# Reading the page numbers of a paged cache between the key transfers, and moving the value steps to later levels

## What was changed

The reads of the value quarters' page numbers move: `ids_ahead` is shared by all calls, and behind the issue of each key quarter n from 10 to 31 its engine reads the numbers of quarter n + 26, so that quarters 36 to 57 have theirs before the keys end; 58 to 63 read theirs when their turn comes. In the lanes, the scan gets one more (empty) step at its end, HGRN2's level 0 is made in two steps (four of its jobs, then two) and carries no value steps; the softmax's transposition stands beside its first half. Levels 0 (second half) to 3 have four value steps each, levels 4 and 5 five, level 6 six. The unit steps move with them, and the square of the scan's gated output goes from the scan's end to level 4.

```diff
@@ -313,7 +313,7 @@
         mp_stat = m(3, 16)
 
         NPG = 4
-        AHEAD = 12
+        AHEAD = 11
         NPV = 6
         pages = carve(WS, 0, NPV, 4, 2 * P)
         ms_s = carve(WS, NPG * 4 * 2 * P, PAST)
@@ -467,14 +467,13 @@
             return [eng.value_load(PTAB[0:1, (2 * i + e) * NPAGE + pg:(2 * i + e) * NPAGE + pg + 1], min_val=0,
                                    max_val=a["cache_moba_k"].shape[1] - 1) for i in range(4)]
 
+        ids_ahead = {}
+
         def load_pages(eng, quarters):
 
-            early = {}
             for n in quarters:
                 cache = a["cache_moba_k"] if n < 32 else a["cache_moba_v"]
-                if n >= 32 + NPG and not early:
-                    early = {q: page_ids(eng, q) for q in quarters if 32 + NPG <= q < 32 + NPG + 2 * AHEAD}
-                ids = early[n] if n in early else page_ids(eng, n)
+                ids = ids_ahead.pop(n) if n in ids_ahead else page_ids(eng, n)
                 if NPG <= n < 32 + NPG:
                     eng.wait_ge(S("satt_turned"), 2 * (n - NPG) + 2)
                 elif 32 + NPG <= n < 32 + NPV:
@@ -487,6 +486,8 @@
                     eng.dma_start(pages[:, page_slot(n), i, :],
                                   cache[0].rearrange("g p h d -> g p (h d)")[bass.ds(ids[i], 1)].rearrange("g p n -> (g p) n"))\
                        .then_inc(pages_sem(n)[0], 16)
+                if 32 - 2 * AHEAD <= n < 32:
+                    ids_ahead[n + NPG + 2 * AHEAD] = page_ids(eng, n + NPG + 2 * AHEAD)
 
 
         Y_ORDER = (0, 4, 1, 2, 3)
@@ -2021,6 +2022,7 @@
                     yield
 
             yield
+            yield
 
         def ssm_norm_tensor(pe):
             pe.wait_ge(S("tail_sq"), 1)
@@ -2205,9 +2208,8 @@
             s.dma_start(o["ssm_p"][0, 0].rearrange("(c e) q n -> (e q) c n", e=2), s_fin).then_inc(S("ssm_states_out"), 16)
             s.wait_ge(S("states_made"), 1)
             s.dma_start(o["ssm_s"][0].rearrange("b (c e) q n -> (e q) b c n", e=2), s_h0).then_inc(S("ssm_states_out"), 16)
-            s.wait_ge(S("ssm_gated"), NT)
             hgrn_exps(s, 1)
-            A.activation(xdt, OM[:, 2:4, :], ACT.Square).then_inc(S("tail_sq"), 1)
+            yield
 
 
 
@@ -2345,6 +2347,8 @@
                 if j == 6:
                     v.wait_ge(S("h_lv_mm"), H_MM[6])
                     tail_decay_vector(v, 0, h_b, hq, h_q1[:, 1], h_d)
+                if j == 0:
+                    yield
                 yield
             v.wait_ge(S("h_lv_out"), placed)
             tt(lev[:, H_PACKED, :], lev[:, H_PACKED, :], lev[:, 6, :], ALU.subtract)
@@ -2378,6 +2382,8 @@
                 B = 1 << j if j >= H_PACKED else 2 * P
                 for n0 in range(0, len(H_JOBS[j]), 2):
                     w = H_JOBS[j][n0][1]
+                    if j == 0 and n0 == 4:
+                        yield
                     if placed + n0 + 1 >= 4 and j <= H_PACKED:
                         pe.wait_ge(S("h_lv_out"), placed + n0 - 2)
                     lo = 0 if w == P else SEQ
@@ -2575,8 +2581,13 @@
 
         def hgrn_scalar(s):
             for j in range(8):
+                if j == 0:
+                    yield
                 if j + 2 < 8:
                     hgrn_exps(s, j + 2)
+                if j == 4:
+                    s.wait_ge(S("ssm_gated"), NT)
+                    A.activation(xdt, OM[:, 2:4, :], ACT.Square).then_inc(S("tail_sq"), 1)
                 if j in (5, 6):
                     decay_scalar(s, j - 5)
                 if j == 6:
@@ -3389,8 +3400,8 @@
             yield from hgrn
 
 
-        LANES = "m".join(["pp"] + ["pppp"] * 14 + ["ppp"] * 3 + ["pppp", "p", "ppppp", "pppp"]
-                         + ["ppppu"] * 6 + ["ppppuunu"] + ["pnpnp", "", ""])
+        LANES = "m".join(["pp"] + ["pppp"] * 14 + ["ppp"] * 3 + ["pppp", "p", "", "", "ppppp"]
+                         + ["ppppu"] * 4 + ["pppppuu"] * 2 + ["ppppppu"] + ["pn", "npp", "n", ""])
 
         def lanes(main, pages_, unit, norm):
             steps = {"m": main, "p": pages_, "u": unit, "n": norm}
```

## The program it belongs to

```python
def moba_sample(k_cache, v_cache, layer, page_table, slopes, q, k_new, v_new):
    ...
    k_past = k_cache[layer, page_table].reshape(db, past, H, dh)     # 16 pages of 128 tokens per sample
    ...
    kblocks = k_past[:, :r0].reshape(db, nbp, MOBA_BLOCK, H, dh)
    gate = jnp.einsum('bqhd,bnhd->bhqn', q, jnp.mean(kblocks, axis=2))
    _, idx = lax.top_k(gate, n_sel)
    ...                                                              # softmax over 3 blocks and the own tokens
    o = jnp.einsum('bhqnk,bhqnkd->bhqd', p_sel, vs) + jnp.einsum('bhqk,bkhd->bhqd', p_own, own_v)

def gla_chunked(q, k, v, log_f, s0):                                 # HGRN2
    def step(S, inp):
        bcum = jnp.cumsum(gc, axis=1)
        dec = jnp.exp(jnp.where(mask, bcum[:, :, None] - bcum[:, None, :], -jnp.inf))
        att = jnp.einsum('blhk,bshk,blshk->blsh', qc, kc, dec)
        ...
```

## Where the time went without the edit

| what | value |
|---|---|
| time, median of 3 runs (lowest to highest) | 1295.14 us (1293.94 to 1295.97) |
| the profiled execution | 1296.34 us, span 1294.7 us |
| TensorE busy / VectorE / ScalarE / GpSimd | 92% / 46% / 35% / 34% of the span |
| mean granted TensorE clock | 0.941 of full speed |
| key quarters issued | 256.6 to 347.0 us |
| value quarters issued | 347.5 to 450.9 us |
| stretch 382 to 455 us | TensorE busy 48.4 of 73 us |

### One profiled run, no edit

How to read it: one execution, slowest core, us unless ns; L and a number is a source line. 1 busy time by engine, 2 the same in 40 slices (tenths; PEclk the granted TensorE clock), 3 DMA queues, 4 the chain that set the end, 5 groups by cost and what they waited for, 6 DMA issues and landing times.

```text
span 1294.7 us, 25364 instructions
## 1 busy us (share of the span) xinstructions
PE 1189.1 (92%) x10272; PEld 1024.8 (79%) x10272; DVE 599.0 (46%) x1067; ACT 450.7 (35%) x803; POOL 440.6 (34%) x370
## 2 busy tenths in 40 slices
PE   5999999888974788998898989998999999999998
PEld 5999987755643458887797965897999999987775
DVE  4699645236375478522437245247333333421003
ACT  6333243255431234332445134255222222321212
POOL 6443531153304402155251400242334334333331
PEclk8999999989956788899898989998999999999999
DMA  5332321066627821334250675131232232222221
GB/s 142 83 98 66 98 71 52 11 209 179 207 82 210 269 89 32 99 114 117 83 146 4 188 248 196 34 114 34 83 98 82 86 95 82 88 92 82 82 82 69
DMA packets 176382, 139.03 MB, mean 107 GB/s; under 512 B 16007, under 2 KB 162872, under 8 KB 176266
## 3 DMA queue, kind: packets, MB, share of 16 engines
q1 hardware_dynamic: 166610, 115.98, 30.6%
q0 software_dynamic: 7200, 20.23, 5.1%
q10 hardware_dynamic: 2456, 1.21, 0.3%
HBM read 129.41 MB, written 7.97 MB: 106 GB/s over the span
## 4 chain that ended last, share of the span: by engine, by line
PE 71%; DVE 15%; ACT 4%; issue 3%; SPq 2%; DMA 2%; POOL 2%; POOLq 0%; DVEq 0%; ACTq 0%
PE PS L262 63%; PE PS L265 7%; DVE PROJ L1912 3%; DVE SC L686 2%; DVE PROJ L1913 1%; DVE XN L914 1%; DVE PROJ L686 1%; SPq L467 1%; DVE XT L686 1%; POOL W_LO L246 1%; DVE XN_parts L906 1%; DVE XN L686 1%; DMA PROJ<-in_x_sample 1%; SPq L487 0%; ACT W_HI L237 0%
## 5 line engine op out<-in xcount | busy, mean ns | idle before, releaser
L246 POOL TENSOR_TENSOR W_LO<-W,W_HI 128x1024 fp32r<-128x1024 f32 x128 | 314.6, 2462 | 647.4 <-ACT W_HI L237 647.4
L262 PE MATMUL PS<-XN_parts,W_HI 128*128 128x272 f32 x1184 | 340.6, 288 | 0.0
L262 PE MATMUL PS<-OM_parts,W_HI 128*128 128x272 f32 x960 | 277.5, 289 | 0.0
L262 PEld LDWEIGHTS PS<-XN_parts,W_HI 128*128 128x128 f32 x1184 | 223.2, 188 | 0.0
L237 ACT ACTIVATE W_HI<-W 128x1024 fp32r<-128x1024 f32 x128 | 134.2, 1053 | 210.7 <-PE PS L262 210.7
L262 PE MATMUL PS<-OM_parts,W_LO 128*128 128x272 f32 x704 | 203.9, 290 | 0.0
L262 PE MATMUL PS<-SC_parts,W_HI 128*128 128x272 f32 x608 | 180.0, 296 | 3.3 <-POOL W_LO L246 3.1
L262 PEld LDWEIGHTS PS<-OM_parts,W_HI 128*128 128x128 f32 x960 | 181.9, 189 | 0.1
L262 PE MATMUL PS<-SC_parts,W_LO 128*128 128x272 f32 x608 | 176.8, 291 | 0.0
L262 PEld LDWEIGHTS PS<-OM_parts,W_LO 128*128 128x128 f32 x704 | 132.3, 188 | 0.0
L262 PEld LDWEIGHTS PS<-SC_parts,W_HI 128*128 128x128 f32 x608 | 115.6, 190 | 7.8 <-issue 5.7
(11 more groups left out here) (398 smaller groups left out, 2091.8 us busy)
## 6 DMA issues: line engine op xcount, KB each, us to landing
W<-in_w_gu SPq DMA_DIRECT2D x44, 512.0 KB, 3.8
W<-in_w_in SPq DMA_DIRECT2D x30, 512.0 KB, 3.8
W<-in_w_down SPq DMA_DIRECT2D x22, 512.0 KB, 3.7
W_scratch<-in_cache_moba_k SPq DMA_DIRECT2D x64, 128.0 KB, 2.5
W_scratch<-in_cache_moba_k POOLq DMA_DIRECT2D x64, 128.0 KB, 2.5
W_scratch<-in_cache_moba_v SPq DMA_DIRECT2D x64, 128.0 KB, 2.8
W_scratch<-in_cache_moba_v POOLq DMA_DIRECT2D x64, 128.0 KB, 3.4
W<-in_w_xkv SPq DMA_DIRECT2D x16, 512.0 KB, 3.6
```

The costliest lines, as they stand in the source:

```text
L246: nc.gpsimd.tensor_tensor(hi_lo(n)[1], raw_chunk(n), hi_lo(n)[0].bitcast(F32), ALU.subtract).then_inc(S("weights_split"), 1)
L262: return nc.tensor.matmul(out, lhsT, rhs, start=start, stop=stop, skip_group_check=True)
```

## On the chip

About level: a run takes 0.44% less time than it did.

The kernel after takes 1291.12 us (median of 20 runs) beside 1295.98 us of the kernel before (20 runs): ratio 0.9956, 95% interval 0.9942 to 0.997, so 5 us faster where 11 were forecast. Its profiled execution took 1287.35 us (span 1285.7, mean granted clock 0.953). It lies 4 us under its own median, so the two profiled spans overstate the gain; what follows goes by stages.

What follows compares the result with a forecast made beforehand. It took late value pages, delayed by serial page-number reads on SyncE and GpSimd, to hold TensorE. Its terms -15 + 5 - 3 + 1 = -12, with 1 us lost behind, gave about -11 us: 1284 us, range 1275 to 1292.

Steps and rivals of the forecast that it cites:

- TensorE is held by late pages, and serial reads of page numbers make them late: Value half of the sample attention: 22.5 us of TensorE's waits end with value pages, blamed on register work on two queues.
- The two blocks: Queues silent while reading page numbers: SyncE 17.7 us for 32, GpSimd 28.9 us for 48; the change takes both away.
- about 17 of the 22.5 us: TensorE's waits for value pages: the part counted as removed by the change, less what bandwidth takes back.
- 13 to 17: Value stage: us gained, with the values ending at 438 to 442 us instead of 455.
- The estimate: Value stage: 26 quarters of 0.52 MB at 269 GB/s need at least 51 us from about 387 us.
- The keys: Key stage: second reads lengthen GpSimd's round from 5.6 to 6.9 us, 13 us late at quarter 31, partly hidden by buffers.
- The charge for TensorE: Key stage: 5 us of stalled turns, the rest of GpSimd's lateness being hidden by the four buffers.
- The lanes: New step order around the softmax: 3 us gained in TensorE's idle time, under 1 us lost to two more steps.
- filled gaps at the softmax: The split first level fills about 3 us of TensorE's idle time around the softmax.
- two more steps: Two additional lane steps cost under 1 us, entered as +1.
- -15 (values): Term of the sum for the value stage, from a gain of 13 to 17 us.
- 1 (behind): Time lost again to a slower stage behind: 1 us, taking the sum from -12 to about -11 us.

## Afterwards

### Why the prediction was wrong

**The main cause of the 5 us.** The gain comes from the order of work on ScalarE, not from the earlier reading of the page numbers. The change gives the scan one more step and lets the softmax's turning follow it, so that the exponentials of HGRN2's level 1 run ahead of the softmax's copies on ScalarE instead of behind them. VectorE's wait for them fell from 5.07 to 0.53 us, and the value steps, which stand behind VectorE's levels, began 5.6 us nearer to the end of the keys (24.5 us behind it before, 18.9 after). With this order alone, one `yield` moved in the kernel before and all else as it was, the kernel took 1287.70 us, ratio 0.9951 (0.9927 to 0.9974), as much as the whole change with 0.9956. With the new lanes and the old reads it took 1287.92 us (0.9939); with the new reads and the old lanes 1298.29 us (1.0013, interval 0.9991 to 1.0035). The traces divide in the same way: VectorE's wait was 5.07 us in the kernel before and 5.78 with the new reads alone, and 0.42 to 0.53 us in the whole change, in the new lanes alone and with the one `yield` moved. What the rest of the new lanes (the moved value steps) adds is not separated from nothing, and no run has them without the new order; the stores of the scan's states, which stand ahead of the exponentials, always moved with them.

**TensorE is held by late pages, and serial reads of page numbers make them late: the waits were there, but the reads made only a small part of them.** The two blocks were there as read, 17.7 us on SyncE and 28.9 us on GpSimd, and they went. The step that failed is the next one, that about 17 of the 22.5 us go with them. After the change TensorE waited 17.8 us for value pages and 5.4 us for key pages, 23.2 in all. In the new lanes it waited 23.5 us for value pages with the old reads and 18.0 us with no page number read twice and no block of reads: 5.5 us were the reads'. The DMA engines were full (share 1.10, 286 GB/s) around the 8.1 us stall that was left, and issuing HGRN2's state and the decay rows three quarters of SyncE's later only moved the stall (10.6 us, 9 us later) and left the time at 1290.68 us. Under the new lanes the moved reads shortened the stretch from first to last value from 67.8 to 60.4 us: 7 us where 13 to 17 were counted. The estimate's start (387 us, measured 387.0) and rate (269 GB/s, measured 269) came out, both with some luck: the start is the sum of two shifts, the keys 7.9 us later and the values 5.6 us nearer to them, and the rate is a mean that fell from 302 to 238 GB/s on the way. But it counted the value pages alone: 16.2 MB passed instead of 13.6, 1.6 MB of them HGRN2's state and the decay rows, and the values ended at 447.4 us instead of 438 to 442. By that rate the 2.6 MB are 10 us (an estimate; no run leaves them out). It also compared the end with the old order's 455 us, in which four quarters stood behind HGRN2's level 7. Level 7 began only 2.5 us earlier (447.3 against 449.8 us), and what follows hangs on level 7: HGRN2 ended 3.1 us earlier though the values ended 8.3 us earlier.

**The keys: right mechanism, undersized.** GpSimd's round was forecast at 6.9 us and measured 6.8, with quarter 31 issued 12 us later (forecast 13). The charge for TensorE, 5 us, should have been 8: its keys ended at 368.1 instead of 360.2 us. In time the price was larger still, by the medians. With the value quarters reusing the key quarters' registers, so that nothing is read twice (other value pages are loaded then, of the same size and in the same order), the kernel took 1279.95 us, 11 us below the kernel after. And the prediction named GpSimd alone: with GpSimd's second reads taken out and SyncE's kept the time was 1291.85 us, for SyncE's round takes 6.5 us and is also too slow for the keys' 5.6 us.

**The lanes: the term was mis-sized and its reason was wrong.** They were entered as -3 us for filled gaps at the softmax and +1 us for two more steps, so -2 us; the new lanes with the old reads measured -8 us. The row that tells why was there before: VectorE idle for 5.1 us, ended by ScalarE's exponentials. The split of level 0 wasn't needed for the earlier start: with level 0 whole and only the steps moved the kernel took 1290.57 us (0.9954), with its first value step at 381.4 us, and what the split adds to that is not separated from nothing.

**The sum.** Forecast: -15 (values) + 5 (keys) - 3 + 1 (lanes) + 1 (behind) = -11 us. By the runs: lanes -8; reads given back in the values about 8 (new lanes with old reads 1287.92, with no second reads 1279.95), reads paid for in the keys about 11 (1279.95 to 1291.12). That is -5, and its two halves on the reads cancel within what the runs separate: whether the moved reads cost 3 us or nothing is open, since 0.9939 (0.9915 to 0.9963) and 0.9956 (0.9942 to 0.997) overlap. Also not settled is why the kernel without second reads is 11 us below the whole change by the medians, where HGRN2's end in the two profiled executions differs by 7 us and their spans by 5.7; by the nearest edges of the two intervals it is at least 6.

On the cost of a read, the page "DMA: Bandwidth & Descriptors" of the Trainium skill gives, under "Latency and other measured facts", a floor of about 600 ns for a `tensor_load`. The reading of one number as a whole comes near it in the kernel before, with 0.55 us on SyncE (17.7 us for 32) and 0.60 us on GpSimd (28.9 us for 48). The load instruction in it is shorter than that floor, a median of 265 ns on SyncE and 287 on GpSimd; the measurement decides, and what a round of reads costs is the whole (minimum, median and maximum in ns, first and last start in us):

```profile
L467 SPq TENSOR_LOAD <-PTAB x128: 260/265/500, 200.6 to 445.3; - x128
L467 POOLq TENSOR_LOAD <-PTAB x128: 282/287/1072, 228.0 to 447.9; - x128
```

### What to carry to other kernels

Before work is moved "into the gaps" of a queue, add up the queue's own time for one round (here reads 2.2, reads 2.2 and issues 2.1 us on SyncE, 6.5 in all) and compare it with the pace of the consumer (5.6 us): a queue that waits only 1.3 us in a round (5.6 less 2.2 and 2.1) has no gap for 2.2 us more. Where an engine's small waits end at work of another engine that stood behind unrelated work in the same queue (5.1 us for the exponentials behind the copies), reorder that first; it needs no bandwidth and no registers. And a stall in front of a transfer is worth its length only if the transfers behind it can also come sooner; look at the DMA share of that stretch.

### What the hardware showed

- Two queues that issue gathered pages, with HGRN2's state and the decay rows among them, fill the 16 DMA engines: share 1.10 with 286 GB/s in 396 to 415 us of the kernel after. The rate in such a stretch isn't fixed; with HGRN2's state and the decay rows issued at 405.2 to 413.3 us instead of 395.1 to 402.8, the same stretch moved 323 GB/s at a share of 1.08.

The stretch in that kernel:

```profile
396.00:415.00 19.00, 15.12 (x200) 9.81 (x196) 15.36 (x27) 9.49 (x15) 12.17 (x24) 1.00 1.08 323
```

- A short wait for a page can be followed by a lower TensorE clock. In the kernel with second reads on SyncE alone, TensorE waited 2.35 us for a key page; the four turns behind the wait took 1.11 us at a granted clock of 0.50 (the 1.2 GHz level), those shortly before it 0.65. The granted clock of 330 to 340 us was 0.83 beside 1.00 in the kernel before, where TensorE's longest wait in that stretch was 1.26 us. The turns, and the stretch with the slow ones:

```profile
330.47 0.65 PE L265 MATMUL PS<-CN,W_scratch 128*128 128x128 f32 x4
...
333.83 1.11 PE L265 MATMUL PS<-CN,W_scratch 128*128 128x128 f32 x4 [2.35 <-DMA W_scratch<-in_cache_moba_k]
```

```profile
333.90:335.00 1.10, 1.10 (x6) 0.77 (x8) 0.00 (x0) 0.02 (x1) 0.56 (x2) 0.50 0.65 186
```
